# Two products of the first pair placed between the turns of token blocks 3 and 4, and the first weight load issued after block 2

## What was changed

Blocks 0, 1 and 2 become the first load group, 3 and 4 the second. The first weight load is issued after block 2 instead of block 4. TensorE turns blocks 0 to 2, runs products 1 and 2 of the first pair (both steps), turns blocks 3 and 4, and goes on with product 6. Block 4 goes to banks 6 and 7, since banks 0, 1, 3 and 4 now hold products, and each half waits for the copy that frees its bank. VectorE's order is as before.

```diff
-        X_GROUP = (0, 0, 1, 1, 1, 2, 2, 2, 2)
+        X_GROUP = (0, 0, 0, 1, 1, 2, 2, 2, 2)
...
-            for b in range(5):
+            for b in range(3):
                 x_block(b)
             up_load(0, 0, 0, 0)
-            for b in range(5, 9):
+            for b in range(3, 9):
                 x_block(b)
             up_load(0, 1, 0, 0)
...
-                    bank = u % 8 if b < 5 else 6 + half
+                    bank = u % 8 if b < 4 else 6 + half
                     if b >= 4:
-                        pe.wait_ge(x_ready, u - 7 if b == 4 else u - 1)
+                        pe.wait_ge(x_ready, u - 1)
...
                     else:
-                        pe.wait_ge(x_ready, 10)
+                        pe.wait_ge(x_ready, 6)
...
-                        if ff == 0 and p == 0 and k in (7, 5):
+                        if ff == 0 and p == 0 and k == 2:
+                            turn_in(3)
+                            turn_in(4)
+                        elif ff == 0 and p == 0 and k in (7, 5):
                             turn_in((5, 7)[k == 5])
                             turn_in((6, 8)[k == 5])
...
             pe.wait_ge(consts, 1)
-            for b in range(5):
+            for b in range(3):
                 turn_in(b)
             pe.wait_ge(consts, 2)
             ffn(0)
...
-                    bank = u % 8
+                    bank = u % 8 if b < 4 else 6 + half
                     dve.wait_ge(x_turned, u + 1)
                     V.tensor_copy(ACTS[:, 4 * half:4 * half + 4, b * P:b * P + rows],
```

## What the kernel has to compute

```python
def swiglu(x, wg, wu, wd):
    return (jax.nn.silu(x @ wg) * (x @ wu)) @ wd

def ffn_sublayer(x, wg, wu, wd, g, b):
    return layer_norm(DN_ALPHA * x + 0.5 * swiglu(x, wg, wu, wd), g, b)
...
    hp = ffn_sublayer(yp, ffn1_wg[l], ffn1_wu[l], ffn1_wd[l], ln1_g[l], ln1_b[l])
    hs = ffn_sublayer(ys, ffn1_wg[l], ffn1_wu[l], ffn1_wd[l], ln1_g[l], ln1_b[l])
```

## Baseline

| | before |
|---|---|
| median time, 3 runs | 2496.65 us (2494.89 to 2497.21) |
| the profiled execution's own time | 2495.25 us |
| its span | 2493.5 us |
| TensorE matmul busy | 2400.3 us, 96% of the span |
| VectorE / ScalarE / GpSimd busy | 68% / 28% / 34% |
| TensorE's first wait, for the token blocks | 6.1 us |
| mean granted clock of TensorE | 0.984 |

### Profiler output for the unedited kernel

One profiled execution on the slowest core, in us unless ns is written; L12 is line 12 of the kernel. 1 busy time (PEld: TensorE's weight loads), 2 busy tenths in 40 slices (PEclk: granted clock), 3 DMA queues, 4 the chain that ended last, 5 costly groups with the idle time before them and its releaser, 6 DMA issues.

```text
span 2493.5 us, 34135 instructions
## 1 busy us (share of the span) xinstructions
PE 2400.3 (96%) x12589; PEld 2002.1 (80%) x12589; DVE 1696.9 (68%) x2854; ACT 703.2 (28%) x1427; POOL 857.0 (34%) x916
## 2 busy tenths in 40 slices
PE   8999999999999999999998899999999999999997
PEld 7788888888887747887776677788878888888886
DVE  5665666588963287898788866435676666677875
ACT  2122222200033166662232245512312222210014
POOL 4344444455553101110000021413344444444561
PEclk9999999999999999999999889999999999999998
DMA  6021213374201303320000021102012212147301
GB/s 178 18 94 51 88 66 102 111 282 155 81 22 34 91 20 105 97 85 18 1 19 1 11 62 37 48 22 80 9 51 70 93 55 90 60 175 278 140 18 68
DMA packets 136932, 192.37 MB, mean 77 GB/s; under 512 B 18473, under 2 KB 85145, under 8 KB 136513
## 3 DMA queue, kind: packets, MB, share of 16 engines
q1 hardware_dynamic: 129328, 169.71, 20.3%
q0 software_dynamic: 7440, 20.49, 3.0%
HBM read 160.12 MB, written 30.06 MB: 76 GB/s over the span
## 4 chain that ended last, share of the span: by engine, by line
PE 85%; DVE 10%; ACT 2%; POOL 2%; issue 2%; DMA 1%; SPq 0%; DVEq 0%; POOLq 0%; ACTq 0%
PE ps L1920 37%; PE ps L2014 16%; PE ps L704 8%; PE ps L709 6%; PE ps L1041 4%; PE ps L929 2%; PE ps L771 2%; PE ps L2017 2%; PE ps L903 2%; PE ps L830 1%; PE ps L749 1%; PE ps L762 1%; PE ps L916 1%; POOL big L2802 1%; DVE weight_ring L1582 1%
## 5 line engine op out<-in xcount | busy, mean ns | idle before, releaser
L1920 PE MATMUL ps<-big 128*128 128x258 f32 x1760 | 409.5, 380 | 0.3 <-DVE big L2349 0.2
L1920 PEld LDWEIGHTS ps<-big 128*128 128x128 f32 x1760 | 333.6, 190 | 50.5 <-issue 1.0
L2185 ACT ACTIVATE down_weights<-ps 128x258 f32<-128x258 f32 x370 | 142.7, 386 | 711.3 <-PE ps L1920 711.2
L2445 DVE TENSOR_TENSOR down_weights<-ps,down_weights 128x258 f32<-128x258 f32 x330 | 139.4, 425 | 267.5 <-ACT down_weights L2185 191.5
L704 PE MATMUL ps<-acts,weight_ring 128*128 128x344 f32 x768 | 235.5, 457 | 0.0
L704 PEld LDWEIGHTS ps<-acts,weight_ring 128*128 128x128 f32 x768 | 141.8, 190 | 77.8 <-issue 12.2
L2014 PE MATMUL ps<-big,aux 128*128 128x258 f32 x840 | 192.1, 383 | 4.1 <-DVE big L2557 3.1
L2749 POOL TENSOR_TENSOR big<-weight_ring 128x256 f32<-128x256 f32 x100 | 75.5, 757 | 348.6 <-PE ps L1920 314.9
L2014 PEld LDWEIGHTS ps<-big,aux 128*128 128x128 f32 x840 | 160.0, 191 | 29.3 <-DVE big L2557 4.0
L709 PE MATMUL ps<-weight_ring,acts 128*128 128x256 f32 (+3 forms) x864 | 181.2, 365 | 0.0
L709 PEld LDWEIGHTS ps<-weight_ring,acts 128*128 128x128 f32 (+1 forms) x864 | 143.3, 181 | 26.9 <-issue 1.3
(11 more groups left out here) (445 smaller groups left out, 4624.1 us busy)
## 6 DMA issues: line engine op xcount, KB each, us to landing
big<-scratch_hidden SPq DMA_DIRECT2D x12, 2838.0 KB, 11.2
weight_ring<-ffn_wd SPq DMA_DIRECT2D x8, 2816.0 KB, 9.8
scratch_hidden<-down_weights SPq DMA_DIRECT2D x40, 516.0 KB, 2.8
weight_ring<-ffn_wg SPq DMA_DIRECT2D x20, 1024.0 KB, 7.9
weight_ring<-ffn_wu SPq DMA_DIRECT2D x20, 1024.0 KB
down_weights<-ffn_wd SPq DMA_DIRECT2D x4, 2816.0 KB, 20.5
weight_ring<-w_in SPq DMA_DIRECT2D x9, 1024.0 KB, 5.4
big<-x_prompt SPq DMA_DIRECT2D x8, 512.0 KB, 5.5
```

Of the source, the lines that this page charges most:

```text
L1920: last = M(PS[:, 3 * e + bank, 0:TQ], lhs[:, i, :], rhs[:, i, :], start=begin and i == 0, stop=end and i == n - 1, skip_group_check=True)
L2185: A(st(e, c), PS[:, 3 * e, 0:TQ], ACT.Copy).then_inc(cp_done, 1)
L2445: V.tensor_tensor(out, PS[:, 3 * e + bank, 0:TQ], st(e, part), ALU.add).then_inc(add_done, 1)
```

## Timing with the edit

Change in run time: +0.2%.

| | before | after |
|---|---|---|
| median time, 13 runs each | 2496.61 us (2494.45 to 2498.75) | 2502.19 us (2500.29 to 2504.03) |
| ratio to before, 95% interval | | 1.002 (1.0013 to 1.0028) |
| span of the profiled execution | 2493.5 us | 2500.5 us |
| TensorE's first product starts | 15.03 us | 13.47 us |
| first token sum starts (VectorE) | 14.96 us | 20.49 us |

The changed kernel is slower, by 5.6 us or 0.22% of the medians; the interval reaches to both sides of 0.2%. The totals of the profile's page show none of it: TensorE does the same work, in a longer span.

The account below looks back on a forecast made before the run. In the first 25 us TensorE waits for token blocks, then VectorE's token sums; afterwards it is 96% busy. Third product 3.4 us late, about 0.5 given back: 2496.65 + 2.9 = 2499.6 us, range 2496.0 to 2503.5.

Parts of the forecast that it names:

- slower end: TensorE stands 3 us after the transposes, then runs four products at 6 instead of 12 per us: 3 to 4 us more, 2503 us.
- the sum: Whole kernel: 2496.65 + 2.9 = 2499.6 us, plus 0.12%, within 0.2%.
- First products earlier: TensorE's first products, after three blocks' transposes and copies, start near 13.1 us in place of 15.03, 1.9 us earlier.
- The rate of 6 in a microsecond: TensorE's early transposes go at 6 per us, so 24 take about 4.9 us with gaps, to 12.2 us.
- Product 6 later: The third product waits for late turns, copies and three token sums (2.0 us): starts at 22.1 us, 3.4 us late.
- The next products: Products after the third run more smoothly on TensorE, which gives back about 0.5 us of the 3.4 us delay.

## Afterwards

### Why the prediction held, and where it was off

Forecast were 2499.6 us, in a range of 2496.0 to 2503.5, and a change within 0.2% as the likeliest; measured were 2502.19 us, plus 0.22%, with an interval of 0.13% to 0.28%, so on which side of 0.2% the change lies is not decided. The direction and the chain of causes were right; the forecast rise of 2.9 us was half of the 5.6 that came. The range held because it took in the slower end that the prediction had named, not because the sum was near.

The main cause of the loss: the token sums, which product 6 waits for, need blocks 3 and 4, and the change puts the turns of these blocks behind two products. The first sum starts at 20.49 us instead of 14.96, and product 6 at 22.54 instead of 18.66. With the load order alone changed, and all turns before the products, the kernel took 2498.94 us against 2497.49 of before, 1.0007 (0.9997 to 1.0017). With the old load order and the products between the turns it took 2502.67 us, 1.0023 (1.0013 to 1.0032). With the turns behind one product instead of two it took 2499.44 us.

In the table, "filled" means that matmuls whose results nobody reads were put into TensorE's wait for the sums; the figure in brackets is the time over that of the kernel before, run beside it.

| kernel | first product, us | product 6 behind it, us | 16 records of products 6 and 7, us | last turn ends, us | time, us |
|---|---|---|---|---|---|
| before | 15.03 | 3.63 | 4.27 | 28.98 | 2496.61 |
| changed | 13.47 | 9.07 | 5.41 | 34.00 | 2502.19 (+5.58) |
| load order alone | 16.14 | 3.55 | 3.65 | 29.39 | 2498.94 (+1.45) |
| old load order, products between the turns | 13.34 | 9.07 | 5.38 | 33.84 | 2502.67 (+5.18) |
| turns behind one product | 13.16 | 7.33 | 3.73 | 30.26 | 2499.44 (+1.95) |
| changed, wait filled with 12 matmuls | 14.12 | 11.25 | 3.65 | 35.06 | 2502.62 (+5.13) |
| changed, wait filled with 6 matmuls | 12.90 | 9.07 | 3.73 | 31.74 | 2501.14 (+4.44), one run |

Point by point:

- First products earlier. Forecast 1.9 us, measured 1.56 (15.03 to 13.47). They wait for the copies and not for the weights, as forecast; the 24 early transposes took 5.35 us and not 4.9. The rate of 6 in a microsecond that the prediction went by is a count of all transposes that touch the microsecond: in both traces the early ones start 0.21 us apart, which is under 5 in a microsecond.
- Product 6 later. Forecast 3.4 us, to 22.1; measured 3.88, to 22.54. The chain forecast (two products, the turns with two bank waits, four copies, three sums at 0.68 us) is the chain of the trace; the late first products carry 0.4 us of the miss.
- The next products. Here the prediction failed: its sum took 0.5 us back, since products 6 and 7 would run without the small waits of before. They run without them, but in the trace at the lower clock: 5.41 us where before took 4.27, so 1.14 us are lost and not 0.5 won. The prediction had this as its strongest way to a slower end, TensorE falling to its early rate behind the wait of 3 us, over the next four products, and priced it at 3 to 4 us. The lower clock ended at 26.3 us, within the first two of these products, so the price was half of that: 5.41 against 3.73 us with the wait filled with 6 matmuls, 1.68 us.
- The sum: -1.56 + 5.44 (9.07 for 3.63 from the first product to product 6) + 1.14 = 5.02 us at the end of the turns, 34.00 against 28.98. At 49.95 us, at the next place where TensorE waits for VectorE, it is still 5.02 us (44.93 before), and in these two traces it is 5.0 us still at 1,008 us, by the same matmul in both. Behind that the traces part (the two spans differ by 7.0 us), where each falls to the lower clock at times of its own. The medians grew by 5.6 us. The 0.6 us left over are unexplained; in the four other kernels that were run ten times, the growth of the time and the lateness of the last turn differ by up to 1.0 us either way. That a shift made here reaches the end nearly whole fits all of these.

The lower clock does not follow every stand, so its part of the loss is shown for the two traces that have it (5.41 and 5.38 us for the 16 records) and not for every execution. Further on, from between 104 and 111 us, TensorE waits 2.7 us for VectorE in all seven kernels; in three of the traces the clock falls behind that wait and in four it does not. Here are the kernel before and the one with the load order alone changed, both behind this wait:

```profile
108.00:109.00 1.00, 1.00 (x4) 0.81 (x3) 0.96 (x2) 0.00 (x0) 0.00 (x0) 0.50 0.00 0
```

```profile
108.00:109.00 1.00, 1.00 (x6) 0.86 (x6) 0.96 (x2) 0.00 (x0) 0.39 (x1) 1.00 0.00 0
```

How a stand of TensorE can set the clock is also a rule of the Trainium skill: the page "TensorE: Matmul & The Clock Gate", section "HAM oscillation — how this bites in real kernels", says that a wait between groups of matmuls can make the gate slow the array again, so that the next group starts slow. The trace agrees: 1.00 before the stand of 2.88 us, 0.50 behind it, and 1.00 in both runs with the stand filled with matmuls.

### What to carry to other kernels

Before an engine's work is put earlier, ask what the next thing on that engine waits for, and whether the work that was overtaken feeds it: two products won 1.56 us here, and the sums behind the overtaken turns lost 5.44 us against them. An operand that another engine must still turn into sums goes first, and work that has its operands goes into the wait for it: with product 2 in the wait, 1.95 us of loss were left of 5.6, though no order tried here beat the one before. A stand of TensorE can cost twice, by its length and by slower matmuls behind it (1.68 us here), so look at the granted clock in single microseconds behind each new wait, in more than one trace.

### What the runs showed that was not expected

- A stand of 2.88 us was followed by more than three microseconds at the lower clock in both kernels that have it, while a stand of 1.14 us (turns behind one product) was followed by none. The length does not decide it alone: a wait of 2.7 us for VectorE, which begins between 104 and 111 us in all seven kernels, was followed by a fall in three traces of seven. There the fall cost next to nothing, since a wait follows soon: TensorE's next wait for VectorE is 0.3 to 0.4 us in the three traces with the fall and 1.9 us in the four without.
- The granted clock printed for the first microseconds is not a reading. The clock's first entry in the trace is at 11.85 us in the kernel before and at 12.66 us in the changed one; ahead of it the view prints 1.00 for want of an entry. The starts of the transposes tell more: in the kernel before they lie 0.21 us apart until 11.8 us and 0.11 us behind that. So the early transposes ran at half the later pace, and in the changed kernel all 24 of them did (5.35 us). The clock's first entry comes between 10.7 and 13.1 us in the seven traces, and the 24 transposes took 4.4 to 5.4 us in the six kernels that begin with them: a part of the 1.56 us that the first products won hangs on this.
- VectorE's token sums follow one another every 0.61 us when GpSimd is idle (20.49, 21.10, 21.71 us in the changed kernel) and about every 1.14 us when GpSimd makes weight sums beside them (16.16, 17.29, 18.43 us in the kernel before). GpSimd is slowed as well: its third pair of sums took 2.31 us there and 1.42 us in the changed kernel, where VectorE made no sums beside it. Rows of the kernel before:

```profile
15.64 2.31 POOL L2756 TENSOR_TENSOR big<-big,weight_ring 128x256 f32<-128x256 f32 x2
16.16 1.21 DVE L2325 TENSOR_TENSOR big<-acts 128x516 f32<-128x516 f32 x1
...
17.29 1.21 DVE L2328 TENSOR_TENSOR weight_ring<-acts,weight_ring 128x516 f32<-128x516 f32 x1
```

This fits the run with the load order alone, which starts GpSimd at 10.32 us and has it done when the sums begin: products 6 and 7 took 3.65 us there and 4.27 before, and of its late start of 1.1 us 0.7 came back by the last turn. The Trainium skill, "SBUF — State Buffer", section "SBUF: two separate sides", says that VectorE with two SBUF inputs and a GpSimd operation that reads SBUF exclude each other from a shared port pair; the two paces agree with that.

- One float32 matmul of 258 columns, as the kernel writes it, leaves two matmul records, about 0.22 us each: 12 of them, 24 records, took 5.22 us.
